# Latent-attention heads: sums of squares and inverse roots in narrow TensorE tiles

### Which function is being tuned?

```python
def rms_norm(x):
    xf = x.astype(jnp.float32)
    return (xf * lax.rsqrt(jnp.mean(xf * xf, axis=-1, keepdims=True) + EPS)).astype(x.dtype)

def mla_queries(pq, q_lora_norm, w_uq, q_norm):
    ...
    q = (cq @ w_uq).reshape(b, n, MLA_HEADS, QK_DIM)     # 4 heads x (128 + 64)
    return rms_norm(q) * q_norm

def mla_keys_values(pkv, pkr, kv_lora_norm, w_ukv, k_norm):
    ...
    k = rms_norm(jnp.concatenate([k_nope, k_rope], axis=-1)) * k_norm
    return k, v
```

### What was edited?

The sums now take a small picking matrix as the stationary operand, 32 columns wide with a one in the column that is the unit's row, and move the squares through it. A unit's columns are cut into four quarters, and each quarter goes to its own 32-column tile of the array, hence to its own 32 partitions of the result; the sums of all units of a part accumulate in one PSUM bank. Mean, root and reciprocal are taken on the rows [128 x 128] as they lie. The spreading takes 32 rows of a quarter as the contraction (row tile), a broadcast column of the identity as weights (or, for the rotary half, a `couples` table made once, which sends two heads to 64 partitions each), and moves the rows of factors. Each quarter writes its own bank; units alternate between banks 0 to 3 and 4 to 7, so the second unit also waits until both parts' sums have been read out of banks 6 and 7. VectorE's multiplication of the nope part becomes one instruction per head (it was one for two heads).

```diff
-        pick = s.sb("pick", [P, 4, 2])
+        pick = s.sb("pick", [P, 3, 66])
...
-        rs = s.sb("rs", [P, columns[2], 2])
+        rs, couples = s.sb("rs", [P, 2, P]), s.sb("couples", [P, MOST, P])
         bank = s.ps("bank", [P, 8, 512])
...
+        ss = [bank[:, 6 + j, 0:P] for j in range(2)]
+        bc = bank[:].rearrange("p (a c) (b t) -> p a c b t", a=2, t=P)
...
                 def sums(u):
                     j, _, n, _ = units[u]
+                    w, r = n // 4, base[u]
                     pe.wait_ge(squared, u + 1)
-                    for c in range(n // P):
-                        t = slice(c * P, (c + 1) * P)
-                        for i, (x, p) in enumerate(((sq[:, u % 2, 0, t], 0), (sq[:, u % 2, 1, t], 1),
-                                                    (sqr[:, u % 2, t], 3 - j))):
-                            mm = nc.tensor.matmul(ss[j][:, first[u] - columns[j] + c], x, pick[:, p], start=(i == 0),
-                                                  stop=(i == 2))
+                    for i, (x, row, p) in enumerate(((sq[:, u % 2, 0], r, 0), (sq[:, u % 2, 1], r + 1, 0),
+                                                     (sqr[:, u % 2], r, 2 - j))):
+                        for c in QUARTERS:
+                            mm = nc.tensor.matmul(ss[j][32 * c:32 * c + 32, 0:w], pick[:, p, 32 - row:64 - row],
+                                                  x[:, c * w:(c + 1) * w], start=(r + i == 0),
+                                                  stop=(part_ends(u) and i == 2), tile_position=(0, 32 * c))
                     mm.then_inc(summed, 1)
 
                 def put_back(j):
...
-                        for h in range(2):
-                            for c in range(n // P):
-                                nc.tensor.matmul(pn[:, i % 2, h, c * P:(c + 1) * P],
-                                                 rs[:, first[u] + c, h:h + 1].to_broadcast([P, P]), ident,
-                                                 start=True, stop=True)
-                        for c in range(n // P):
-                            for h in range(2):
-                                mm = nc.tensor.matmul(pr[h * 64:h * 64 + 64, i % 2, c * P:(c + 1) * P],
-                                                      rs[:, first[u] + c, h:h + 1].to_broadcast([P, 64]), ident,
-                                                      start=True, stop=True, tile_position=(0, h * 64))
+                        for b in range(3):
+                            for c in QUARTERS:
+                                q = slice(32 * c, 32 * c + 32)
+                                if b < 2:
+                                    rows = ident[q, 32 * c + r + b:32 * c + r + b + 1].to_broadcast([32, P])
+                                else:
+                                    rows = couples[q, r // 2]
+                                mm = nc.tensor.matmul(bc[:, i % 2, c, b, 0:w], rows, rs[q, j, 0:w], start=True,
+                                                      stop=True)
                         mm.then_inc(spread, 1)
...
-                    own = nope[:, 2 * m:2 * m + 2, t0:t0 + n]
-                    nc.vector.scalar_tensor_tensor(own, own, g[:, j:j + 1], pn[:, i % 2, :, 0:n], ALU.mult, ALU.mult)
-                    src = rope[:, m if parts[j][4] is None else 0, t0:t0 + n]
-                    nc.vector.tensor_tensor(rope[:, m, t0:t0 + n], src, pr[:, i % 2, 0:n], ALU.mult).then_inc(done, 1)
+                    for h in range(2):
+                        own = nope[:, 2 * m + h, t0:t0 + n].rearrange("p (c t) -> p c t", c=4)
+                        nc.vector.scalar_tensor_tensor(own, own, g[:, j:j + 1], bc[:, i % 2, :, h, 0:n // 4],
+                                                       ALU.mult, ALU.mult)
...
+                    nc.vector.tensor_tensor(to, src, bc[:, i % 2, :, 2, 0:n // 4], ALU.mult).then_inc(done, 1)
```

More of the change, by code:

```diff
@@ L2868, in heads, with part_ends @@
     order = [u if parts[units[u][0]][4] is None else u ^ 1 for u in range(N)]
-    first = [sum(x[2] for x in units[:u]) // P for u in range(N)]
-    columns = [0] + [sum(x[2] for x in units[:e]) // P for e in part_end]
+    base = [2 * (u - (part_end[0] if units[u][0] else 0)) for u in range(N)]
+    QUARTERS = range(4)
+    MOST = max(part_end[0], N - part_end[0])
+    assert units[0][2] == W and units[part_end[0]][2] == W
     tables = [t0 for t0, _ in LAT]
+    def part_ends(u):
+        return u + 1 in part_end
     def projected(u):
@@ L2895, in heads @@
         pr = bank[:, 4:6]
-        ss = [bank[:, 6 + j, 0:2 * (columns[j + 1] - columns[j])].rearrange("p (c h) -> p c h", h=2) for j in range(2)]
+        ss = [bank[:, 6 + j, 0:P] for j in range(2)]
+        bc = bank[:].rearrange("p (a c) (b t) -> p a c b t", a=2, t=P)
         k_loaded, q_loaded, tables_loaded = s.sem("k_loaded"), s.sem("q_loaded"), s.sem("tables")
-        v_done, v_read, picked = s.sem("v_done"), s.sem("v_read"), s.sem("picked")
+        v_done, v_read, cleared, picked = s.sem("v_done"), s.sem("v_read"), s.sem("cleared"), s.sem("picked")
+        coupled = s.sem("coupled")
         nope_done, rope_done, squared, kept = s.sem("nope"), s.sem("rope"), s.sem("squared"), s.sem("kept")
@@ L2985, in put_back @@
                         u = order[i]
-                        n = units[u][2]
+                        w, r = units[u][2] // 4, base[u]
+                        if i == 1:
+                            pe.wait_ge(mean_done, 2)
                         if i >= 2:
                             pe.wait_ge(done, i - 1)
-                        for h in range(2):
-                            for c in range(n // P):
-                                nc.tensor.matmul(pn[:, i % 2, h, c * P:(c + 1) * P],
-                                                 rs[:, first[u] + c, h:h + 1].to_broadcast([P, P]), ident,
-                                                 start=True, stop=True)
-                        for c in range(n // P):
-                            for h in range(2):
-                                mm = nc.tensor.matmul(pr[h * 64:h * 64 + 64, i % 2, c * P:(c + 1) * P],
-                                                      rs[:, first[u] + c, h:h + 1].to_broadcast([P, 64]), ident,
-                                                      start=True, stop=True, tile_position=(0, h * 64))
+                        for b in range(3):
[7 more added lines that the diff above has]
+                                                      stop=True)
                         mm.then_inc(spread, 1)
@@ L3011, in _ @@
                 pe.wait_ge(scaled, len(turns))
+                pe.wait_ge(coupled, 4)
                 put_back(0)
@@ L3016, in roots @@
                 act.wait_ge(mean_done, j + 1)
-                own = rs[:, columns[j]:columns[j + 1]]
-                nc.scalar.activation(own, own, ACT.Sqrt).then_inc(rooted, 1)
+                nc.scalar.activation(rs[:, j], rs[:, j], ACT.Sqrt).then_inc(rooted, 1)
             @block.scalar
@@ L3052, in _ @@
             def _(dve):
[L3055 to L3063, removed]
+                nc.vector.memset(pick[:], 0.0).then_inc(cleared, 1)
+                dve.wait_ge(cleared, 1)
+                nc.vector.memset(pick[:, 0, 32:33], 1.0)
+                nc.vector.memset(pick[0:64, 1, 32:33], 1.0)
+                nc.vector.memset(pick[64:P, 1, 33:34], 1.0)
+                nc.vector.memset(pick[:, 2, 32:34], 0.5).then_inc(picked, 1)
+                for c in QUARTERS:
+                    q = slice(32 * c, 32 * c + 32)
+                    nc.vector.tensor_copy(couples[q].rearrange("p a (h i) -> p (a h) i", h=2),
+                                          ident[q, 32 * c:32 * c + 2 * MOST].unsqueeze(2).to_broadcast([32, 2 * MOST, 64])
+                                          ).then_inc(coupled, 1)
                 dve.wait_ge(tables_loaded, 32 * len(tables))
@@ L3073, in means @@
                     dve.wait_ge(summed, part_end[j])
-                    nc.vector.tensor_scalar(rs[:, columns[j]:columns[j + 1]], ss[j], 1.0 / QK, EPS, ALU.mult, ALU.add
-                                            ).then_inc(mean_done, 1)
+                    nc.vector.tensor_scalar(rs[:, j], ss[j], 1.0 / QK, EPS, ALU.mult, ALU.add).then_inc(mean_done, 1)
                 def inverses(j):
                     dve.wait_ge(rooted, j + 1)
-                    own = rs[:, columns[j]:columns[j + 1]]
-                    nc.vector.reciprocal(own, own).then_inc(inv_done, 1)
+                    nc.vector.reciprocal(rs[:, j], rs[:, j]).then_inc(inv_done, 1)
                 keep(0)
@@ L3107, in _ @@
                     dve.wait_ge(spread, i + 1)
-                    own = nope[:, 2 * m:2 * m + 2, t0:t0 + n]
-                    nc.vector.scalar_tensor_tensor(own, own, g[:, j:j + 1], pn[:, i % 2, :, 0:n], ALU.mult, ALU.mult)
-                    src = rope[:, m if parts[j][4] is None else 0, t0:t0 + n]
```

(8 more changed lines are left out.)

### What did one profiled run look like?

One profiled execution on the slowest core, in us unless ns is written; L12 is line 12 of the kernel. 1 busy time (PEld: TensorE's weight loads), 2 busy tenths in 40 slices (PEclk: granted clock), 3 DMA queues, 4 the chain that ended last, 5 costly groups with the idle time before them and its releaser, 6 DMA issues. The chain is left out here.

```text
span 5021.3 us, 88132 instructions
## 1 busy us (share of the span) xinstructions
PE 4531.7 (90%) x38566; PEld 3539.9 (70%) x38566; DVE 2122.5 (42%) x3012; ACT 1365.7 (27%) x2025; POOL 1066.1 (21%) x756
## 2 busy tenths in 40 slices
PE   6999997999998989999969899988998789997897
PEld 3878876899974568888858577754555666775675
DVE  2027544444443242432350234345564412444886
ACT  2115212222221110000031213234554211332675
POOL 2310113434431223333321000111121111001211
PEclk8999997999999999999979899988999788998898
DMA  7310100000017211111120100057886210003898
GB/s 269 100 48 1 51 19 25 4 4 4 4 69 272 67 34 50 46 50 46 42 101 17 42 5 1 26 210 247 269 272 197 77 33 20 1 18 113 304 375 292
DMA packets 322591, 480.24 MB, mean 96 GB/s; under 512 B 43665, under 2 KB 201323, under 8 KB 313043
## 3 DMA queue, kind: packets, MB, share of 16 engines
q1 hardware_dynamic: 301778, 399.61, 23.2%
q0 software_dynamic: 17024, 63.11, 4.6%
q10 hardware_dynamic: 3456, 12.58, 0.7%
HBM read 420.71 MB, written 54.53 MB: 95 GB/s over the span
## 5 line engine op out<-in xcount | busy, mean ns | idle before, releaser
L3856 DVE TENSOR_TENSOR l_experts_lo<-l_raw_room,l_experts_hi 128x1024 fp32r<-128x1024 f32 x256 | 300.1, 1219 | 65.1 <-ACT l_experts_hi L3792 64.8
L3792 ACT ACTIVATE l_experts_hi<-l_raw_room 128x1024 fp32r<-128x1024 f32 x256 | 256.4, 1060 | 69.4 <-PEq L69 33.9
L180 PE MATMUL mlp_ps<-h_hi,mlp_w_hi 128*128 128x512 f32 x512 | 200.6, 392 | 6.5 <-DVE h_lo L565 6.5
L180 PE MATMUL mlp_ps<-h_lo,mlp_w_hi 128*128 128x512 f32 x512 | 199.8, 390 | 0.0
L180 PE MATMUL mlp_ps<-h_hi,mlp_w_lo 128*128 128x512 f32 x512 | 199.7, 390 | 0.0
L1767 POOL TENSOR_TENSOR rec_lv<-rec_ab,rec_masks 128x512 f32<-128x512 f32 x120 | 145.1, 1227 | 245.5 <-DVE rec_ab L1684 158.9
L1703 DVE TENSOR_TENSOR rec_x<-rec_x,rec_all_ps 128x1024 f32<-128x1024 f32 (+1 forms) x100 | 111.4, 1114 | 192.8 <-PE rec_all_ps L1485 192.8
L2351 ACT ACTIVATE mlp_hid_hi<-mlp_pos 128x1024 f32 x32 | 34.0, 1062 | 569.3 <-DVE mlp_pos L2365 569.3
L155 POOL CAST mlp_w_hi<-mlp_w 128x1024 fp32r<-128x1024 f32 x64 | 68.4, 1068 | 501.5 <-issue 227.9
L180 PE MATMUL mlp_ps<-mlp_hid_hi,mlp_w_hi 128*128 128x512 f32 x448 | 174.3, 389 | 0.0
L180 PE MATMUL mlp_ps<-mlp_hid_lo,mlp_w_hi 128*128 128x512 f32 x448 | 174.3, 389 | 0.0
(11 more groups left out here) (737 smaller groups left out, 11781.1 us busy)
## 6 DMA issues: line engine op xcount, KB each, us to landing
l_raw_room<-in_w_gate_dram SPq DMA_DIRECT2D x128, 512.0 KB, 5.8
l_raw_room<-in_w_up_dram SPq DMA_DIRECT2D x128, 512.0 KB, 7.3
l_experts_raw_down<-in_w_down_dram SPq DMA_DIRECT2D x64, 1024.0 KB, 5.0
rec_out_w_ada<-in_w_ada_dram SPq DMA_DIRECT2D x24, 1024.0 KB, 11.9
mlp_w<-in_w_mlp_up_dram SPq DMA_DIRECT2D x32, 512.0 KB, 3.8
mlp_w<-in_w_mlp_down_dram SPq DMA_DIRECT2D x32, 512.0 KB, 3.5
l_choose_w_ada<-in_w_ada_dram POOLq DMA_DIRECT2D x16, 1024.0 KB, 17.1
l_in_w<-in_w_in_dram SPq DMA_DIRECT2D x18, 512.0 KB, 4.2
```

The lines of the kernel that those rows point to most:

```text
L180: mm = self.nc.tensor.matmul(ps[0:rows, c, 0:n], w[b][:, k, 0:rows], x[:, k, t0:t0 + n], start=(k + j == 0), stop=(k == kt - 1 and j == 2))
L3792: nc.scalar.activation(hi[:, q % RING], piece(e, u), ACT.Copy).then_inc(hi_done, 1)
L3856: nc.vector.tensor_tensor(lo[:, q % RING], piece(e, u), hi[:, q % RING].bitcast(F32), ALU.subtract).then_inc(lo_done, 1)
```

### How fast was the old version?

| | before |
|---|---|
| median of three runs | 5026.24 us |
| span of the profiled execution (core 0, its slowest and only core) | 5021.3 us |
| TensorE matmul busy | 4531.7 us (90%) |
| VectorE busy | 2122.5 us (42%) |
| ScalarE busy | 1365.7 us (27%) |
| mean granted TensorE clock | 0.937 of full |

### What was predicted before the run?

The prediction took TensorE to bound the heads stage, in series with its neighbours. Sums 35 us plus spreading 12 us less 2 us for reciprocals made 45 us saved, hence 4981 us, range 4960 to 5006.

### Did it help?

New time over old: 0.9844, so faster.

The changed kernel takes 4947.61 us (median of four runs, 4945.15 to 4949.38) against 5025.67 us for the kernel before (median of four, one run more than ahead of the change): 78.1 us less, a ratio of 0.9844 with a 95% interval of [0.983, 0.9858].

A forecast was written before the change was run, and what follows sets the result against it.

The forecast's parts named there:

- TensorE sets the pace there: Heads stage: TensorE is busy for all 49.00 us while queries are projected, VectorE and ScalarE under 12 us.
- A thinner load may lower the clock: Sums of squares: lighter TensorE work might reduce its clock, one reason only 35 us was counted; no separate size given.
- A unit's 24 passes take 0.8 to 1.0 us with four tiles abreast: Sums of squares: 24 passes of a 512-token unit, four column tiles abreast, 0.8 to 1.0 us against 3.9 us.
- The forecast's own sign of overlap: Column tiles: sixteen half-width passes took 1.09 us against 2.05 us for full ones, so tiles run side by side.
- The sums give 35 us: Sums of squares on TensorE: about 74 us over both layers before the change, of which 35 us comes back.
- 3.9 us a unit: Old sums of squares: measured TensorE time per 512-token unit, taken as 39.1 us over 10 in the first layer.
- waits among the keys: Key projection is short, so TensorE will wait for the squares; one reason only 35 us was counted.
- The spreading gives 12 us: Spreading of factors: a unit goes from about 2.9 us to 2.3 or 2.6 us; 12 us over 19 units' worth.
- VectorE's three instructions: Spreading: VectorE's work per unit after the change, 2 x 0.74 + 0.68 = 2.16 us, setting about 2.3 us.
- 2.6 us a unit if the row tiles did not overlap: Spreading: if 128-column weight loads still go one by one, TensorE sets the pace, near 2.6 us a unit.
- The reciprocals: Reciprocals of the factors: they become longer and give back 1 to 2 us of the gain.
- narrow tiles run one after the other, near 5040 us: Sums and spreading: passes in series at about 128 ns, 3.1 us a unit, ending near 5040 us; slower given 0.03.

### Why the forecast missed the size

**The main cause: two gains, of which one was not in the sum.** The heads stage lost 81.9 us. By the runs this is 47.5 us for work that now runs side by side (30.5 us in the sums, 17.0 us in the spreading) and 34.4 us for TensorE's granted clock, which the old sums had held down. The forecast's own two gains, 35 and 12 us, come to 47 us; the clock is the term that it lacked. The clock's part was shown by itself: the kernel before, with nothing changed but zeros appended to the two columns that move through each block of squares, so that 128 move, took 4991.65 us, 33.1 us less, with the clock at 1.00 where it had been 0.71 to 0.95. The rest, from there to the changed kernel's 4947.61 us, is about 45 us (78.1 less 33.1). Taking its two parts out of the changed kernel one at a time agrees: with all sums in one column tile it took 36.6 us more, some 5 us of them for work which that form adds, by estimate, and with the spreading alone put back over the whole array 16.7 us more.

**"TensorE sets the pace there": right.** It was busy for 50.23 of 50.23 us while the first layer's queries were projected, and what it was relieved of came back.

**"A thinner load may lower the clock": the step that failed.** The forecast counted the clock as a possible loss. The trace of before already had the clue: a clock of 0.87 in a stretch in which TensorE had no idle time, and in the second layer 0.71 and 0.80. It alternated between its two levels, 1.2 and 2.4 GHz (0.50 from 2863 to 2866 us, 1.00 from 2869 to 2876 us), in stretches in which the sums, weight loads with two columns moving between them, took 61.5 of 159.0 us. With 128 columns moving per load, in the old form, in the new, or in the new with all quarters in one tile, those stretches stood at 1.00. A stretch in which TensorE is called busy and its clock is below one has a price to be put into the sum: here 34 us of 227.5 us, and length times clock, stretch by stretch, would have given 36 us. The Trainium skill, in "TensorE: Matmul & The Clock Gate", section "Why this matters for your kernels", tells how to keep the clock up: keep TensorE busy continuously, without long idle gaps between bursts of matmuls. By that rule the first layer's queries, projected before the change with no gap at all, should have run at full clock; this case's trace shows 0.87, and the trace decides.

The sums brought the clock down, but others paid most of it. Of the 30.0 us that the projection stretches lost when the zeros were appended, the sums gave 7.2 us (from 61.5 to 54.3) and the projections and rotations between them, with 256 or 512 columns moving, 22.9 us (from 103.7 to 80.8). The forecast put nothing on these. In the kernel before, the same eight passes of a unit of queries took 6.05 us mostly at the low clock and 3.51 us at the full one, by the starts of the next rows at 2867.62 and 2874.11 us:

```profile
2861.57 6.22 PE L2952 MATMUL l_heads_bank<-l_pq,l_heads_wn 128*128 128x512 f32 x8
...
2870.60 3.68 PE L2952 MATMUL l_heads_bank<-l_pq,l_heads_wn 128*128 128x512 f32 x8
```

**"A unit's 24 passes take 0.8 to 1.0 us with four tiles abreast": right.** They took 0.79 us. With all quarters in one 32-column tile, hence no two abreast, they took 2.73 us and the kernel 4984.22 us, so it is the overlap and not the shorter loads that gains. The forecast's own sign of overlap, sixteen half-width passes in 1.09 us against 2.05 us, could not tell the two apart. The Trainium skill, in "TensorE: Matmul & The Clock Gate", section "Part 3: Packing small matmuls — row/col tiling", gives 2.38 times for three column tiles with 512 columns moving; here four gave 2.73 / 0.79 = 3.5 times, loads included.

**"The sums give 35 us": nearly right, and by luck.** At a clock of 1.00 on both sides the projections lost 30.5 us (129.0 to 98.5 us). The forecast started from 3.9 us a unit, 74 us in all, put some 17 us in its place (19 units at 0.9 us), and took the other 22 us off for waits among the keys and a lower clock. Both halves were wrong. The 3.9 us added two rows that overlap: in the kernel before, at full clock, the rows of one 128-token block last 0.59 and 0.36 us, but the next block begins 0.67 us after the first, so a unit is 2.7 us, and the old sums held TensorE for 61.5 us as they ran and 54.3 us at full clock. The waits hardly grew: TensorE's idle time in the four stretches went from 3.5 to 4.5 us. The 22 us happened to cover the 20 us, most of them counted twice, by which 74 us exceeded what the old sums cost at full clock.

**"The spreading gives 12 us": too small.** At equal clock it is 17.0 us, and 21.4 us as the traces stand. Two terms were off. VectorE's three instructions were summed to 2.16 us, but they overlap at their ends: the two halves take 1.40 us together, and the next unit begins 1.92 us after. And the row tiles do overlap, 24 passes in 0.75 us at full clock (2885.26 to 2886.01), so TensorE, which the forecast put at 2.6 us a unit if the row tiles did not overlap, no longer sets the pace. The reciprocals, for which the forecast gave back 1 to 2 us, grew by 2.3 us on VectorE (four of 0.34 to 0.39 us became four of 0.94 or 0.95 us).

**What was given back: not shown.** In the spreading TensorE now has little to do and its clock falls to 0.61 and 0.69. The spreading itself does not suffer, since VectorE sets its pace. The attention behind it starts slower in the second layer. In its first 16 us the kernel before made 53 matmuls at a clock of 1.00 (4260.91 to 4276.91 us), the changed kernel 39 at 0.71 (4181.53 to 4197.53 us). Several things keep this from being shown as a cost of the thin spreading. In the first layer the attention started alike before and after, 45 matmuls at 0.73. In the old kernel with 128 columns moving the spreading stood at 1.00; the first layer's attention then started at 1.00, but the second layer's at 0.79. With the sums' passes listed tile after tile, not with the tiles in turn, the spreading was as thin as in the changed kernel (0.72 and 0.63), and the attention started at 0.90 and 0.87. And with every pass of the spreading doubled the second layer's attention was back at 1.00 and 53, but the median, 4949.11 us, did not fall. The profiled executions before and after differ by 73.8 us, 8.1 us less than the 81.9 us of the stage; but what lies outside the projection and spreading stretches, where only the heads stage's setting-up differs, takes anything from 4786.8 to 4801.9 us in the traces of the kernel before, the changed kernel and four of the experiments. So where the 8 us went cannot be told.

**The way to the other side, "narrow tiles run one after the other, near 5040 us": tried, and still faster.** With the sums put one after the other in one tile the kernel took 4984.22 us, 0.8% faster than before, though its unit of sums was as slow as the old one at full clock: the clock had risen all the same, and the spreading kept its own gain. Row tiles one after the other in the spreading were not tried.

### What carries over to other kernels?

Read the granted clock beside the busy share, stage by stage: a TensorE that is busy all the time at 0.7 to 0.9 of its clock is a cost to be priced, and changing what is stationary and what moves can remove it. Before rebuilding such products try the cheap form: here, zeros appended to two moving columns made the old kernel 33 us faster. Narrow products gained here by being spread over different tiles of the array in turn, not by their shorter loads. Durations of neighbouring rows overlap, on TensorE and on VectorE: take what a unit costs from the starts of one unit and the next, not from a sum of durations.

### What did the runs show of the hardware that was not expected?

A pass with two moving columns through a 128 x 128 float32 weight block took as long as one with 128: six passes in 0.67 us either way, at full clock. Yet with two columns the clock of the projection stretches stood at 0.71 to 0.87 and with 128 at 1.00, and three quarters of what that cost was paid by the wide passes between the sums (22.9 of 30.0 us). Passes of one tile listed together, tile after tile, still overlapped in part: 24 in 1.52 us, against 2.73 us in a single tile and 0.79 us with the tiles taken in turn. Doubling the passes of the spreading, in stretches where VectorE sets the pace, left them at 22.88 us in the second layer (22.87 us before the doubling) and 25.20 us in the first (24.20), and raised the granted clock from 0.69 to 1.00 and from 0.61 to 0.94.
